# Modulation rows in a two-block kernel: turned once a group, and eight tiles moved between the retention's projection loads

**Profile.** One profiled execution on the slowest core, in us unless ns is written; L12 is line 12 of the kernel. 1 busy time (PEld: TensorE's weight loads), 2 busy tenths in 40 slices (PEclk: granted clock), 3 DMA queues, 4 the chain that ended last, 5 costly groups with the idle time before them and its releaser, 6 DMA issues. The chain is left out here.

```text
span 2875.3 us, 26014 instructions
## 1 busy us (share of the span) xinstructions
PE 2171.1 (76%) x9844; PEld 1057.4 (37%) x9844; DVE 1336.9 (46%) x2870; ACT 434.5 (15%) x932; POOL 809.1 (28%) x902
## 2 busy tenths in 40 slices
PE   8976897868747656657999699988889986655554
PEld 5544344725312222224574233322245553222222
DVE  3578344979996777774483222112231332101011
ACT  1332100112210211102122210001021221000000
POOL 3335433458777777772010000000000000000000
PEclk9985898979978777788999899999999997788887
DMA  9989999899999999996564799999962469999997
GB/s 364 401 293 370 404 409 346 313 358 393 376 363 367 381 347 368 362 399 247 187 215 160 291 409 409 409 409 409 405 248 88 142 242 364 409 409 409 409 409 287
DMA packets 297103, 976.00 MB, mean 339 GB/s; under 512 B 22673, under 2 KB 23825, under 8 KB 296849
## 3 DMA queue, kind: packets, MB, share of 16 engines
q1 hardware_dynamic: 182770, 562.20, 50.5%
q0 software_dynamic: 114208, 412.14, 37.8%
HBM read 902.97 MB, written 71.30 MB: 339 GB/s over the span
## 5 line engine op out<-in xcount | busy, mean ns | idle before, releaser
L2584 PE MATMUL ps<-big 128*32 128x256 f32 (+1 forms) x4608 | 585.8, 517 | 210.6 <-DMA big<-in_moe_w_up_dram 78.7
L493 PE MATMUL ps<-big 128*128 128x512 f32 (+3 forms) x1648 | 543.5, 490 | 25.7 <-ACT big L2016 7.9
L1942 PE MATMUL ps<-big 128*128 128x512 f32 x512 | 326.0, 779 | 212.1 <-ACT big L1960 100.7
L2584 PEld LDWEIGHTS ps<-big 128*32 128x32 f32 (+1 forms) x4608 | 219.9, 133 | 557.4 <-issue 261.1
L493 PEld LDWEIGHTS ps<-big 128*128 128x128 f32 (+1 forms) x1648 | 306.0, 193 | 249.0 <-issue 218.4
L1994 DVE SCALAR_TENSOR_TENSOR big<-big 128x1024 f32<-128x1024 f32 x256 | 313.6, 1226 | 97.9 <-DMA big<-peer_rows,big 82.4
L1893 POOL DMA_INDIRECT big<-in_peer_v_dram,big x256 | 297.5, 1162 | 129.8 <-issue 73.2
L1886 POOL DMA_INDIRECT big<-peer_rows,big x256 | 282.5, 1103 | 98.9 <-issue 75.0
L1942 PEld LDWEIGHTS ps<-big 128*128 128x128 f32 x512 | 114.8, 242 | 387.7 <-issue 259.4
L2696 DVE TENSOR_TENSOR big<-big,ps 128x512 f32<-128x512 f32 (+1 forms) x32 | 17.8, 555 | 471.7 <-issue 452.1
L659 POOL DMA_DIRECT2D peer_rows<-big x256 | 149.6, 592 | 288.6 <-DVE big L671 288.2
(11 more groups left out here) (378 smaller groups left out, 2032.7 us busy)
## 6 DMA issues: line engine op xcount, KB each, us to landing
big<-in_moe_w_gate_dram SPq DMA_DIRECT2D x64, 2048.0 KB, 24.0
big<-in_moe_w_up_dram SPq DMA_DIRECT2D x64, 2048.0 KB, 24.0
big<-in_moe_w_down_dram SPq DMA_DIRECT2D x64, 2048.0 KB, 24.0
big<-in_peer_u_t_dram POOLq DMA_DIRECT2D x64, 1024.0 KB, 14.0
peer_rows<-big POOLq DMA_DIRECT2D x256, 256.0 KB, 8.5
big<-in_ada_w_dram SPq DMA_DIRECT2D x24, 2048.0 KB, 8.0
big<-in_mlstm_w_in_dram SPq DMA_DIRECT2D x12, 2048.0 KB, 15.4
big<-in_w_in_dram SPq DMA_DIRECT2D x8, 2048.0 KB, 19.6
```

Of the source, the lines that this page charges most:

```text
L493: last = pe.matmul(bank(i), lhsT, rhs, start=(j == 0), stop=(j == len(t.pairs) - 1))
L1942: last = pe.matmul(k.ps[:, 4 + 2 * t + half, :], diag[n // 2 % 4], v_buf[n % NV][:, 512 * half:512 * half + 512], start=(n < PER and n % G ...
L2584: last = pe.matmul(k.ps[q * M:q * M + M, bank, 0:W], lhsT(kc), w4[i % RING][:, c, q * W:q * W + W], start=(kc == 0), stop=(kc == C - 1), s ...
```

**Starting point.**

| what | value |
|---|---|
| median of three executions | 2859.63 us |
| the profiled execution | 2877.04 us, span 2875.3 us |
| TensorE (PE) busy | 2171.1 us, 76% |
| VectorE (DVE) busy | 1336.9 us, 46% |
| ScalarE (ACT) busy | 434.5 us, 15% |
| mean granted clock of TensorE | 0.883 |
| bytes moved | 976.00 MB, mean 339 GB/s |
| modulation products `L616` | 384 instructions, 52.9 us busy, 26.4 us idle before them |

**Computes.**

```python
c_lat = silu(c)[:, None, :]
c_con = silu(c_ctx)[None, None, :]
for i in range(2):
    mod_l = split(c_lat @ ada_w[i] + ada_b[i], 6)
    mod_c = split(c_con @ ada_w[i] + ada_b[i], 6)
    h_lat = modulate(rmsnorm(x, norm_mix_g[i]), mod_l[0], mod_l[1])
    h_ctx = modulate(rmsnorm(ctx, norm_mix_g[i]), mod_c[0], mod_c[1])
    # layer 0: mLSTM scan; layer 1: retention, latent output only
    o_ctx, o_lat = mixer[i](h_ctx, h_lat, ...)
    x = x + mod_l[2] * o_lat
    h_lat = modulate(rmsnorm(x, norm_ffn_g[i]), mod_l[3], mod_l[4])
    x = x + mod_l[5] * expert_choice_ffn(h_lat, ...)   # 16 experts, 3 matrices of 1024 x 1024 each
    if i == 0:
        ctx = ctx + mod_c[2] * o_ctx                   # and the same expert layer for ctx
return rmsnorm(x, final_norm_g)
```

**Modification.**

- `Modulations` works on groups of tiles. All tiles of a group add into one PSUM bank, each on two rows of its own: the condition vectors lie in a buffer of zeros, and a window on it puts them in columns `2i` and `2i+1` of the weights. ScalarE copies once a group and TensorE turns once a group, with more columns. Tiles 4 to 12 are one group, and so are 13 to 15.
- Tiles 16 to 23 are loaded between the eight tiles of `b_in`. VectorE multiplies their eight 128 x 512 pieces by the latent condition's columns and adds them up (one product and seven multiply-adds a tile), and TensorE adds over the partitions with four small products a tile. Nothing of them is left in the head loop but the last two tiles' small products, and nothing in the output projection and the last norm.
- The latents' two gate products of the mLSTM run in two row groups as one tile.
- In the last expert layer the fourth weight loaded ahead waits for the gathered rows, not for the router's product.

```diff
-    tiles("b_in", d["ret_w_in_2"][0], 0, 4096)
-    modulations(NEXT_MODS, LAST_MODS)
+    for a in range(8):
+        tiles("b_in", d["ret_w_in_2"][0], 512 * a, 512 * a + 512)
+        modulations(NEXT_MODS + a, NEXT_MODS + a + 1)
     tiles("b_out", d["ret_w_out_2"][0], 0, D)
-    modulations(LAST_MODS, len(ada))
...
     def turn_rows(self, pe, a):
-        i = a - self.first
-        pe.wait_ge(self.kept, i + 1)
+        g = self.group_of[a]
+        tiles = self.groups[g]
+        at, n = 8 * (tiles[0] - self.first), len(tiles)
+        pe.wait_ge(self.kept, g + 1)
         for b in range(4):
-            at = 2 * (4 * i + b)
-            last = pe.matmul(self.out[:, at:at + 2], self.res[i % 2][:, b * P:(b + 1) * P], self.pick,
-                             start=True, stop=True)
+            last = pe.matmul(self.out[:, at + 2 * n * b:at + 2 * n * b + 2 * n], self.res[g % 2][:, b * P:(b + 1) * P],
+                             self.k.pick[:, 0:2 * n], start=True, stop=True)
...
-            last = pe.matmul(k.ps[q:q + 2, self.banks[i % len(self.banks)], :], self.sc[:, 2 * c:2 * c + 2], w[:, c, :],
-                             start=(c < 4), stop=(c >= 4), skip_group_check=True)
+            last = pe.matmul(k.ps[q:q + width, self.banks[g % len(self.banks)], :],
+                             self.sc[:, c, WIDE_AT - 2 * i:WIDE_AT - 2 * i + width], w[:, c, :],
+                             start=(i == 0 and c < 4), stop=(i == len(tiles) - 1 and c >= 4), skip_group_check=True)
...
+class LatentModulations:
+    def vector(self, dve, a):
+        k, i = self.k, a - self.first
+        n = k.numbers["ada"][a]
+        arrived(k, dve, n)
+        if i >= 2:
+            dve.wait_ge(self.turned, i - 1)
+        w, acc = weights(k, n, 512), self.res[i % 2]
+        k.step_v.after(dve, dve.tensor_scalar(acc, w[:, 0, :], k.cond[:, 0:1], None, ALU.mult))
+        for c in range(1, C):
+            last = dve.scalar_tensor_tensor(out=acc, in0=w[:, c, :], scalar=k.cond[:, 2 * c:2 * c + 1], in1=acc,
+                                            op0=ALU.mult, op1=ALU.add)
+            if c < C - 1:
+                k.step_v.after(dve, last)
+        last.then_inc(self.summed, 1)
+        k.release[n] = (self.summed, i + 1)
+    def tensor(self, pe, a):
+        i = a - self.first
+        pe.wait_ge(self.summed, i + 1)
+        for b in range(4):
+            at = 2 * (4 * i + b)
+            last = pe.matmul(self.out[:, at:at + 2], self.res[i % 2][:, b * P:(b + 1) * P], self.k.ones[:, 0:2],
+                             start=True, stop=True)
+        last.then_inc(self.turned, 1)
...
     def rope(dve, stored):
-        mods.clear_banks(dve)
         vector_places(dve)
         vector_argument(dve, 0)
         vector_argument(dve, 1)
+        for a in range(NEXT_MODS, NEXT_MODS + 2):
+            late.vector(dve, a)
...
                 vector_decay(dve, 0)
                 vector_decay(dve, 1)
+                for a in range(NEXT_MODS + 2, NEXT_MODS + 4):
+                    late.vector(dve, a)
+        for a in range(NEXT_MODS + 4, NEXT_MODS + 6):
+            late.vector(dve, a)
         centre_values(dve, stored)
+        for a in range(NEXT_MODS + 6, NEXT_MODS + 8):
+            late.vector(dve, a)
...
+    late_at = {ends[j + 1]: (NEXT_MODS + j, ) for j in range(4)}
+    late_at[ends[5]] = (NEXT_MODS + 4, NEXT_MODS + 5)
...
-            for a in range(BESIDE_HEADS, LAST_MODS):
-                mods.tensor(pe, a, a > BESIDE_HEADS)
             for h in range(B_HEADS):
                 pe.wait_ge(gated, h + 1)
...
-            mods.turn_rows(pe, LAST_MODS - 1)
```

More of the change, by code:

```diff
@@ L120, with __init__ @@
 class Tile:
-    def __init__(self, pairs, n, load, m, row, dst, gate, bias, s, c, needs):
+    def __init__(self, pairs, n, load, m, row, dst, gate, bias, s, c, needs, groups):
+        self.groups = groups
         self.pairs, self.n, self.load, self.m, self.row = pairs, n, load, m, row
@@ L331, in _ @@
             pool.wait_ge(made, 7)
[L332 to L334 removed]
+            st(pool, pool.tensor_tensor(k.pick[:], k.ident[:, 0:32], k.ident[:, 32:64], ALU.add))
+            st(pool, pool.tensor_tensor(k.pick[:], k.pick[:], k.ident[:, 64:96], ALU.add))
+            st(pool, pool.tensor_tensor(k.pick[:], k.pick[:], k.ident[:, 96:128], ALU.add))
 def norm_transpose(k, name, tiles, xn, hts, affine, upto=0, needs=(), clear=(), mods=None, span=(0, 0), gains=None,
@@ L492, in _ @@
                 for j, (lhsT, rhs) in enumerate(t.pairs):
-                    last = pe.matmul(bank(i), lhsT, rhs, start=(j == 0), stop=(j == len(t.pairs) - 1))
+                    row = 32 * (j % t.groups)
+                    last = pe.matmul(bank(i) if t.groups == 1 else k.ps[row:row + t.m, i % banks, 0:t.n], lhsT, rhs,
+                                     start=(j < t.groups), stop=(j >= len(t.pairs) - t.groups),
+                                     skip_group_check=t.groups > 1)
                 last.then_inc(full.sem, 1)
@@ L535, in gemm, with tile @@
     full.base, free.base = full.base + len(tiles), free.base + len(tiles)
-def tile(pairs, n, load=None, m=P, row=0, dst=None, gate=None, bias=None, s=None, c=None, needs=None):
-    return Tile(pairs, n, load, m, row, dst, gate, bias, s, c, needs)
+def tile(pairs, n, load=None, m=P, row=0, dst=None, gate=None, bias=None, s=None, c=None, needs=None, groups=1):
+    return Tile(pairs, n, load, m, row, dst, gate, bias, s, c, needs, groups)
 def weights(k, n, step):
@@ L559, with __init__ @@
     TILES = 24
-    def __init__(self, k, at, first, last, banks, turned):
+    def __init__(self, k, at, first, last, banks, turned, groups=None):
         self.k, self.first, self.last, self.banks, self.out = k, first, last, banks, turned
-        self.sc, self.pick = k.cond[:], k.pick[:, 0:2]
+        self.groups = groups or [range(a, a + 1) for a in range(first, last)]
+        self.group_of = {a: g for g, tiles in enumerate(self.groups) for a in tiles}
+        self.sc = k.cond_at[:].rearrange("p (c w) -> p c w", w=WIDE)
         self.res = [work(k, at + 18 + 512 * j, 512) for j in range(2)]
@@ L569, in scalar @@
     def scalar(self, act, a):
-        i = a - self.first
[L571 to L574, removed]
+        g = self.group_of[a]
+        if a != self.groups[g][-1]:
+            return
+        act.wait_ge(self.full, a - self.first + 1)
+        if g >= 2:
+            act.wait_ge(self.turned, g - 1)
+        act.activation(self.res[g % 2], self.k.ps[:, self.banks[g % len(self.banks)], :], ACT.Copy).then_inc(self.kept, 1)
     def clear_banks(self, dve):
@@ L582, in vector_end @@
         first, last = first or self.first, last or self.last
[L583 to L592, removed]
+        dve.wait_ge(self.turned, self.group_of[last - 1] + 1)
+        for g in range(self.group_of[first], self.group_of[last - 1] + 1):
+            tiles = self.groups[g]
+            at, n = 8 * (tiles[0] - self.first), len(tiles)
+            turned = self.out[:, at:at + 8 * n].rearrange("p (b i s) -> p i b s", b=4, s=2)
+            for layer in range(2):
+                mine = [a for a in tiles if a // 12 == layer]
+                if mine:
+                    i, n0, n1 = mine[0] - tiles[0], 4 * (mine[0] % 12), 4 * (mine[-1] % 12) + 4
+                    bias = k.col("ada_b")[:, 48 * layer + n0:48 * layer + n1].rearrange("p (i b) -> p i b", b=4)
+                    k.step_v.after(dve, dve.tensor_tensor(
+                        k.mod[:, layer, n0:n1, :].rearrange("p (i b) s -> p i b s", b=4),
+                        turned[:, i:i + len(mine)],
+                        bias.unsqueeze(3).to_broadcast([P, len(mine), 4, 2]), ALU.add))
     def turn_rows(self, pe, a):
-        i = a - self.first
-        pe.wait_ge(self.kept, i + 1)
+        g = self.group_of[a]
+        tiles = self.groups[g]
+        at, n = 8 * (tiles[0] - self.first), len(tiles)
+        pe.wait_ge(self.kept, g + 1)
         for b in range(4):
-            at = 2 * (4 * i + b)
-            last = pe.matmul(self.out[:, at:at + 2], self.res[i % 2][:, b * P:(b + 1) * P], self.pick,
-                             start=True, stop=True)
+            last = pe.matmul(self.out[:, at + 2 * n * b:at + 2 * n * b + 2 * n], self.res[g % 2][:, b * P:(b + 1) * P],
+                             self.k.pick[:, 0:2 * n], start=True, stop=True)
         last.then_inc(self.turned, 1)
@@ L605, in tensor @@
         k = self.k
-        i = a - self.first
+        g = self.group_of[a]
+        tiles = self.groups[g]
+        i, width = a - tiles[0], 2 * len(tiles)
         if i == 0:
-            pe.wait_ge(self.done, len(self.banks))
-        elif follows:
-            self.turn_rows(pe, a - 1)
+            if g == 0:
+                pe.wait_ge(self.done, len(self.banks))
+            elif follows:
+                self.turn_rows(pe, a - 1)
         n = k.numbers["ada"][a]
@@ L618, in tensor, with __init__, vector_end @@
         last.then_inc(self.full, 1)
```

(68 more changed lines are left out.)

30 lines of the change are left out of this document (13 added, 17 removed).

**Effect.** Change in run time: -0.83%.

The kernel after takes 2836.39 us (median of four executions, 2829.36 to 2841.77) against 2860.63 us (2857.07 to 2865.97, four executions): ratio 0.9917, 95% interval 0.9894 to 0.994. That is 24.2 us less; the interval allows 17 to 30 us. The profiled execution has a span of 2840.0 us against 2875.3 us.

What follows compares the result with a forecast made beforehand. TensorE sets the pace where the change acts, DMA bounds the last expert layer. Seven savings less 5.7 us of added small products sum to 26 us; forecast 24 less, 2835 us, 2824 to 2846 in 8 of 10 cases.

Steps and rivals of the forecast that it cites:

- The bound behind it: Last expert layer: bound by DMA (share 0.98), so an earlier start moves its end by as much.
- The head loop and the output projection: Head loop: three products and three turnings go, two small products come, 6.5 us saved; output projection: about 9 us saved.
- The small products added to the projections: Retention's projections: six small products of 0.95 us come in on TensorE, adding 5.7 us.
- VectorE's room: Retention's projections: VectorE, busy 33.49 of 170 us, takes 44 us of sums without any wait of TensorE.
- the size of a sum: VectorE's new work: eight passes of about 0.7 us, some 5.5 us a tile, 44 us in all.
- The added loads: Retention's projections: eight added loads fit, the DMA share going from 0.32 to under 0.6.
- The strongest way to the other side: Sums, ring order and accumulator reuse chain, so TensorE stands for 44 us: 2880 us; slower was given chance 0.03.
- The scan: mLSTM scan: eight of nine turnings of 0.95 us go, 7.6 us, of which 6 counted as VectorE is nearly full.
- The norm before the retention: Norm ahead of the retention: two turnings of 1.05 us and two waits of 0.73 go, 3.5 us saved.
- The last norm: Last norm, ahead of the router's product: 2.5 us saved.
- The gather and the gates: Gather of expert rows with no load beside it: about 2 us saved; joined mLSTM gate products: some 2 us.

**Why the prediction was right, and where its terms were off.**

**The main cause.** The time fell by 24.2 us (2860.63 to 2836.39, ratio 0.9917, interval 0.9894 to 0.994) because work left TensorE in stages whose pace TensorE sets: eight modulation tiles' products went to VectorE, which had room, and twelve turnings of tiles became two. Two runs show the first half. With the products of six of the moved tiles made on TensorE as well, the kernel took 2848.53 us and the retention's projections 187.54 instead of 175.49 us, so each product costs 2.0 us in the projections too, though TensorE waits for nothing there. With each of VectorE's sums made twice, 46 us more work, the kernel took 2833.6 us and the projections the same 175.49 us. For the second half, with each of tiles 4 to 15 turned by itself again the kernel took 2844.69 us and the scan and the norm together 8.3 us more. Read stage by stage, the parts come near the whole: 9.75 us for the eight tiles moved (with them put back alone, from the norm before the retention to the first expert product), 8.3 us for the turnings, 3.3 to 3.5 us for the joined gate products of the mLSTM, and 1.2 to 2.1 us for the load moved away from the gather of expert rows.

**The bound behind it, right.** The prediction held that the last expert layer, limited by DMA, passes an earlier start on in full. From its first product to the end it took 475.39 us before and 474.47 us after; in six more runs it was 472 to 477 us.

**The head loop and the output projection, right.** Forecast 6.5 and 9 us saved; the traces show 6.73 (40.56 to 33.83 us) and 9.70 (the product starts 5.73 instead of 15.43 us behind the gate rows). With tiles 16 to 23 put back alone, both are 40.56 and 15.43 us again.

**The small products added to the projections, right.** Six of them, each adding up a tile's sums over the partitions, were forecast to cost 5.7 us; the projections grew by 5.78.

**VectorE's room, right; the size of a sum a little low.** Forecast 5.5 us a tile and no wait of TensorE; a sum takes 5.8 us, and no small product waits for one. The added loads fit as well: the DMA share of the projections rose from 0.32 to 0.54, forecast under 0.6. The strongest way to the other side, that TensorE stands for all 44 us of sums (2880 us), is refuted by the run with doubled sums.

**The scan, right in its size, hidden in the pair of traces.** Forecast 6 us for eight of nine turnings; over the whole stage only 1.9 us are to be seen between the profiled executions of before and after. Yet from the scan's first modulation product to its last turning 66.36 us (1444.64 to 1511.00) became 60.95 (1432.56 to 1493.51), 5.4 us less. What hides it lies ahead of that product, in the clock at the scan's start. There the granted clock falls to its lower level, 1.2 GHz, for a stretch of two lengths. Windows of 3 us from the scan's start read, before, 0.95, 0.50, 0.50, 0.91, and then 1.00; after, 1.00, 0.55, 0.50, 0.50, 0.50, 0.67, and then 1.00. With the short stretch the scan, up to its last turning, took 74.3 to 74.4 us in three runs of kernels with grouped turnings, with the long one 78.1 us in three; 83.6 us (long, turned one by one) against 78.1 us gives 5.5 us for the turnings. Before had the short one, after the long one. What decides between them isn't settled.

**The norm before the retention, too high.** Forecast 3.5 us saved, measured 2.5. The step missed is the order of loads, not the turnings. With tiles 16 to 23 put back, and with them the old order of loads, the grouped turning brought this stretch from 17.74 to 13.68 us, 4.1 us less. The kernel after takes 15.27 us, 1.6 us more: two more loads are issued in that block, the last issue alone took 5.29 us, and the next stage starts when it is through. TensorE waits 2.72 us there and 1.43 with two loads fewer. The other 0.3 us lie in the three modulation products (7.00 against 6.72 us, granted clock 0.76 and 0.79); with only the two orders of loads put back they took 8.24 us at 0.64, so this stretch moves by up to 1.5 us with the clock alone.

**The last norm, the step that failed.** The prediction gave it 2.5 us, taking two products and two turnings out of the way of the transposes. From the end of the output projection's product to the router's product 12.56 us became 11.45, so 1.1 us were saved. The way was cleared as forecast: the first transpose starts 6.20 us behind that product where it started 9.17, 3.0 us sooner, and TensorE now waits for VectorE's norm. What was left out is the clock. TensorE has nothing to do in those 6.20 us, and from the first transpose to the router's product the granted clock is 0.50. The 16 transposes take 4.12 us, 0.19 of it a wait, instead of 2.27, which gives back 1.85 of the 3.0 us. All six kernels without the two products there had these slow transposes, and in five of them the router's product still took 1.91 us; with tiles 16 to 23 put back alone the clock was 1.00 again, the transposes took 2.27 us and the stretch 12.54. By the Trainium skill, "TensorE: Matmul & The Clock Gate", section "What's actually happening", the lower clock is the default and activity releases it; this trace agrees: from VectorE's first instruction of the norm to the router's product the granted clock was 1.00 before, with the modulation products there, and 0.65 after, without them.

**The gather and the gates, near.** The gather of expert rows, with no load beside it, was given 2 us. From the router's product to the first expert product 23.65 us became 21.92. With tiles 16 to 23 put back, where the router's product again takes 1.06 us as before, the later load alone makes it 21.52, which is 2.1 us less than before; with the load beside the gather again and the tiles in their new places it is 22.67, 1.15 more than 21.52. So the load is worth 1.2 to 2.1 us in single executions, and the lower clock takes 0.4 of it back (21.92 against 21.52). The joined gate tile of the mLSTM was given 2 us and is worth 3.3 to 3.5: at a granted clock of 0.79 to 0.80 at their start the projections took 93.03 and 93.16 us with two tiles, 89.64 and 89.73 with one. In the kernel after the clock rose later (0.68), which left 2.6 us.

**Sum.** The terms added up to 26 us, the forecast was 2835 us, and 2836.39 us were measured. The stages of the two traces add up to 22.6 us, and would to 26.3 had the low clock in the scan lasted as long in both. The terms that were too high (1.4 us for the last norm, 1.0 for the norm before the retention) are made up by those that were too low (0.7 for the output projection, 0.2 for the head loop, 0.6 for the gates as this pair shows them) and by 0.9 us each in the two expert layers, where the change was given nothing: the sum is nearer than two of its parts. The forecast of 24 us less stood 2 below its own terms, and no term of it says why. That the medians lie 24.2 us apart is partly luck: the interval allows 17 to 30.

**What stays open.** The long or short stretch of low clock in the scan, 3.7 us, falls one way or the other for a reason that no run here isolates. The first block varies by more than 10 us between executions, which is why single stages were read from traces and not from times. Each stage's number comes from one trace of each kernel.

**What to carry to other kernels.**

Where one engine is busy without a gap, price a move by that engine's rows alone: a product taken from it is worth its full length, and work given to an engine with room costs nothing until its chain reaches a wait of the first. Look for the engine that takes over: once the products are gone from a short stage, the next chain (here VectorE's norm) sets it, and the gap before TensorE can cost clock in the rows behind it (here 1.85 of 3.0 us saved). Compare two traces stage by stage, each from its own start, and take a stage's difference only when its clock looks the same in both.

**What the runs showed of the hardware that was not expected.**

- An issue on the queue SP takes 0.37 us when nothing is in its way and 5.29 us behind the loads of 2 MB issued just before it, and in the kernel after the next block's first product starts 0.5 us behind such an issue (2088.86 and 2089.38 us). TensorE's idle time ahead of the projections was 2.72 us in the kernel after and 3.02 us in the run with two gate tiles; in that run a lower clock followed (0.65 in the next 4 us), and the first 64 products took 29.40 instead of 27.70 us. The Trainium skill, "DMA: Bandwidth & Descriptors", section "Issuing engines are not separate DMA queues", calls the time to initiate a DMA usually small relative to the DMA; here an issue behind others lasted 5.29 us, about the spacing of two loads of 2 MB in the last expert layer (in the kernel before, products that wait for them start at 2433.35 and 2438.47 us), and the measurement decides.
- Stages that are bound by TensorE at a clock of 1.00 repeat to 0.05 us between executions and kernels (175.49 us for the projections in four traces, 33.83 or 33.84 us for the head loop in six), while the lower clock at the scan's start comes in two lengths, 3.7 us of time apart.
